# A decoder layer on one core: where the next quarter's input is loaded, normed and turned within the last steps of the MLP

## The chip, the cores and the metric

One core of one Trainium2 chip runs the whole kernel. The metric is device time in microseconds (us), the median of several runs. TensorE (PE) multiplies matrices out of SBUF into the eight PSUM banks; ScalarE (ACT) and VectorE (DVE) do the elementwise work; GpSimd (POOL) and SyncE (SP) here mostly issue DMA transfers. Each engine takes its own instructions in the order in which they are written and waits on semaphores for the others.

## The reference

One layer of a hybrid decoder, for a prompt of 2048 tokens and a sample group of 8 x 8 tokens, width 1024:

```
h = RMSNorm(x); z = h @ W_in                     # projections of all heads
x = x + W_out [ RMSNorm(attention) || RMSNorm(o * h_mlstm) ]
x = x + W_down relu(RMSNorm(x) W_up)^2           # W_up 1024 x 4096, W_down 4096 x 1024
y = RMSNorm(x)
```

All in float32. The change concerns the first line for a later part of the prompt (its RMSNorm, and the layout that W_in is multiplied with), which is computed during the third line of the part before.

## The kernel before

**Quarters.** The prompt is worked on in four quarters (`q` 0 to 3) of 512 tokens, four tiles (`j` 0 to 3) of 128 tokens each; the sample group joins in the last one. A quarter goes through units `u` of weights: 6 for the feature-major part of W_in, 4 for its token-major part, 4 for W_out, then 32 for the MLP, 46 in all (`UNITS`). Every matrix is held as a high part (rounded) and a low part (the rest), and each product is three matmuls: high by high, high by low, low by high. ScalarE makes high parts, VectorE low parts (`split_act`, `split_vec`, `high_form`, `low_form`); each makes at step `u` those of unit `u + 1`. So a step of TensorE waits for `w_split` or `f_split` of its unit.

**The MLP's order.** `MLP_ORDER` alternates half a chunk of W_up ("U") with half a chunk of W_down ("D"). The last steps of a quarter are:

| step | name in the code | TensorE's work |
|---|---|---|
| 41 | `UNITS - 5`, D | four tiles, 12 matmuls of 512 columns each |
| 42 | `UNITS - 4`, U | the last seven products of W_up (12 matmuls of 256 columns each) |
| 43 | `UNITS - 3`, D | four tiles, 12 matmuls of 512 columns each |
| 44 | `UNITS - 2`, D | four tiles |
| 45 | `UNITS - 1`, D | four tiles, the quarter's last |

A "U" step forms its result in the Strassen manner: seven products into PSUM banks 0 to 3 (`m_done` counts them), ScalarE's copy of the first (`cp_ok`), and seven sums by VectorE (`take_sum`, counted by `c_add`), with their scratch in the buffer `wide`. The seventh sum of step 42 is taken at the beginning of VectorE's step 43. `square_up` then squares the result, and `low_sum` makes its low part (`u_split`). A "D" step writes banks 4 to 7, and VectorE adds each tile to `x` as it is done (`dn_out`, `dn_read`).

**The work ahead.** For quarters 1 to 3 the input of W_in is made during these steps of the quarter before, two tiles at a time (`b` 0: tiles 0 and 1, `b` 1: tiles 2 and 3):

- `load_ahead(q, j)`, issued on ScalarE's queue: the tile from DRAM. Tiles 0 and 1 go into `PT`, which the sums of weights use until `f_split` is complete; tiles 2 and 3 into `t_plain`, which holds turned inputs of the seven products.
- `stats_ahead(q, b)`, ScalarE: squares with a row sum (L958), later the square root (L960). It waits first for all products of the quarter (`m_done`).
- `scale_ahead(q, b)`, VectorE: mean (L1799), reciprocal root, and the tiles times it in place (L1820).
- `turn_ahead(q, b)`, TensorE: sixteen transposes of 128 x 128 into banks 0 to 3 (L2523).
- `high_ahead(q, b)`, ScalarE (L1002), and `take_ahead(q, b)`, VectorE (L1846): high and low part into `a_hi` and `a_lo`, sixteen instructions each.

The next quarter's first matmul waits for all of `take_ahead`:

```
eng.wait_ge(nx_split.sem, nx_split.at(q, 2 * BLK))
```

ScalarE and VectorE do their parts at the end of a step; TensorE does `turn_ahead(q + 1, 0)` in step 43 and `turn_ahead(q + 1, 1)` in step 44, each ahead of the step's fourth tile.

Of the kernel before, what the change touches and what calls it, by code (L numbers as in the profile page):

```python
# [10 lines left out]
ACT = mybir.ActivationFunctionType  # L11
# [3 lines left out]
P = 128  # L15
D = 1024
# [20 lines left out]
TQ = SEQ // NQ  # L37
BLK = TQ // P
# [11 lines left out]
NC = FF // FC  # L50
U_F, U_T, U_O, U_M = 0, 6, 10, 14
UNITS = U_M + 4 * NC
# [46 lines left out]
N_SEVEN = sum(seven(u) is not None for u in range(UNITS))  # L99
# [94 lines left out]
def u_before(NN, c):  # L194

    return N_PLAIN * 2 * NN + 2 * (2 * c - N_PLAIN) if c else 0
# [12 lines left out]
def hymba_layer(nc, x_prompt, x_sample, cache_k_win, cache_v_win, state_C, state_n, state_m, rel_bias,  # L209
# [5 lines left out]
    with ctx:  # L215
# [202 lines left out]
        def xn_tile(j):  # L418
            return wide[:, 4 * (j % 2):4 * (j % 2) + 4, :].rearrange("p a b -> p (a b)")
# [130 lines left out]

        def ahead_tile(j):

            return PT[:, 2 * j:2 * j + 2, :].rearrange("p a b -> p (a b)") if j < 2 else t_plain[:, (j - 2) * D:(j - 1) * D]

        def spare():

            return t_plain[:, 0:D]
# [31 lines left out]
        def ahead(j):  # L589

            return P, j % 2, slice(j * P, (j + 1) * P)
# [221 lines left out]
        def _(eng):  # L813
# [128 lines left out]

            def load_ahead(q, j):

                if j < 2:
                    eng.wait_ge(f_split.sem, f_split.at(q - 1, 7 * N_SEVEN))
                else:
                    eng.wait_ge(m_done.sem, m_done.at(q - 1, 7 * N_SEVEN - 4))
                eng.dma_start(ahead_tile(j), x_prompt[0, bass.ds(q * TQ + j * P, P), :]).then_inc(nx_in[j // 2].sem, 16)

            def stats_ahead(q, b):

                eng.wait_ge(m_done.sem, m_done.at(q, 0))
                for j in (2 * b, 2 * b + 1):

                    eng.wait_ge(nx_in[b].sem, nx_in[b].at(q, 32))
                    eng.wait_ge(nx_ssq.sem, nx_ssq.at(q, j))
                    eng.activation(kk[:, :, P:P + TQ], ahead_tile(j).rearrange("p (r t) -> p r t", r=2), ACT.Square, accum_out=st[:, 224 + j:225 + j]).then_inc(nx_ssq.sem, 1)  # L958
                eng.wait_ge(nx_var.sem, nx_var.at(q, b + 1))
                eng.activation(ahead_stats(b, 2), ahead_stats(b, 1), ACT.Sqrt).then_inc(nx_root.sem, 1)  # L960

# [33 lines left out]
            def high_ahead(q, b):  # L995
                for j in (2 * b, 2 * b + 1):
                    R, _, cs = ahead(j)
                    for m in range(2):
                        n = 2 * j + m
                        eng.wait_ge(nx_turned.sem, nx_turned.at(q, n + 1))  # L1000
                        for k in range(4):
                            ins = eng.activation(a_hi[:, 4 * m + k, cs], ps[turned_bank(q, n)][:, k * R:(k + 1) * R], ACT.Copy, scale=gains[:, 0, 4 * m + k:4 * m + k + 1])  # L1002
                        ins.then_inc(nx_high.sem, 1)
# [15 lines left out]
            def quarter(q, last):  # L1019
# [229 lines left out]
                def step(u, kind, c, half):  # L1249
                    end = last and u == UNITS - 1  # L1250
                    nq, nu = (q, u + 1) if u + 1 < UNITS else (q + 1, 0)
                    before = u - 1 if u > U_M and seven(u - 1) is not None else None

                    def next_part(n):

                        if end:
                            return
                        if seven(nu) is None:
                            if n % 2 == 0:
                                split_act(eng, nq, last, nu, n // 2)  # L1260
                            return
                        for f in ((0, 1), (2,), (3, 4), (5, 6))[n]:
                            high_form(nq, nu, f)

                    if seven(u) is not None:
                        if seven(u) == 0:
                            t_high_part("T3")
                        if before is not None:
                            square_up(before, 1)
                        take_copy(u)  # L1270
                        next_part(0)
                        next_part(1)
                        if u == UNITS - 4 and not last:
                            for j in range(BLK):
                                load_ahead(q + 1, j)
                        next_part(2)
                        next_part(3)
                        square_up(u, 0)
                    elif kind == "U":
                        next_part(0)  # L1280
                        if half:
                            next_part(1)
                            plain_up(u)
                            next_part(2)
                            next_part(3)
                        else:
                            next_part(2)
                            t_high_part("T1")
                            t_high_part("T2")
                            plain_up(u)  # L1290
                            t_high_part("T4")
                    else:
                        if before is not None:
                            square_up(before, 1)
                        for n in range(4):
                            next_part(n)
                    if u == UNITS - 4 and not last:
                        stats_ahead(q + 1, 0)
                    if u == UNITS - 3 and not last:
                        stats_ahead(q + 1, 1)  # L1300
                        high_ahead(q + 1, 0)
                    if u == UNITS - 2 and not last:
                        high_ahead(q + 1, 1)

                mlp_walk(step)
# [103 lines left out]
        def _(eng):  # L1409
# [403 lines left out]
            def scale_ahead(q, b):  # L1813

                mean_ahead(q, b)
                root_ahead(q, b)
                y = ahead_stats(b, 2)
                eng.wait_ge(nx_vec.sem, nx_vec.at(q, 4 * b + 4))
                for n, j in enumerate((2 * b, 2 * b + 1)):
                    eng.tensor_scalar(ahead_tile(j), ahead_tile(j), y[:, n:n + 1], None, ALU.mult).then_inc(nx_normed.sem, 1)  # L1820
# [170 lines left out]
            def quarter(q, last):  # L1991
# [332 lines left out]
                def step(u, kind, c, half):  # L2324
# [85 lines left out]
                    if u == UNITS - 4 and not last:  # L2410
                        scale_ahead(q + 1, 0)
                    if u == UNITS - 3 and not last:
                        scale_ahead(q + 1, 1)
                        take_ahead(q + 1, 0)
                    if u == UNITS - 2 and not last:
                        take_ahead(q + 1, 1)

                mlp_walk(step)
# [42 lines left out]
        def _(eng):  # L2461
# [331 lines left out]
            def quarter(q, last):  # L2793
# [232 lines left out]
                    product(u, 6, ws, turned_part("T4"))  # L3026

                def step(u, kind, c, half):
                    if u == U_M:
                        return  # L3030
                    if seven(u) is not None:
                        seven_products(u)
                        return
                    unit_ready(q, u)
                    if kind == "U":
                        for n, (t, s) in enumerate(up_order(u, NN)):
                            o = half * 2 * NN + n
                            if o >= 4:
                                eng.wait_ge(up_read.sem, up_read.at(q, o - 3))
                            up_step(u, t, s, n).then_inc(up_out.sem, 1)  # L3040
                    else:
                        b = c % 2
                        eng.wait_ge(u_split.sem, u_split.at(q, u_before(NN, c + 1)))
                        for n, (j, R) in enumerate(down_tiles(last, u)):
                            o = 2 * NT * c + half * NT + n
                            if u == UNITS - 3 and n == 3 and not last:
                                eng.wait_ge(cp_ok.sem, cp_ok.at(q + 1, 0))
                                eng.wait_ge(c_add.sem, c_add.at(q + 1, 0))
                                turn_ahead(q + 1, 0)
                            if u == UNITS - 2 and n == 3 and not last:  # L3050
                                turn_ahead(q + 1, 1)
                            eng.wait_ge(dn_read.sem, dn_read.at(q, max(o - 3, 0)))
                            if j < BLK:
                                ins = gemm(ps[4 + o % 4][:, :], lambda k: (u_hi[b][:, k, j * P:j * P + P], u_lo[b][:, k, j * P:j * P + P]), lambda k: w_at(u, k, 0, 512), range(4))
                            else:
                                ins = gemm_both(ps[4 + o % 4][:, :], lambda k: u_hi[b][:, k, TQ:TMAX + NS], lambda k: w_at(u, k, 0, 512), range(4))
                            ins.then_inc(dn_out.sem, 1)
# [74 lines left out]
```

## Time and profile before

| | |
|---|---|
| median of 3 runs | 2347.6 us (2347.0 to 2349.15) |
| the profiled execution | 2347.0 us, span 2345.2 us |
| mean granted clock of TensorE | 0.997 of full speed |
| busy: TensorE | 2300.8 us, 98% |
| busy: VectorE | 1665.1 us, 71% |
| busy: ScalarE | 1104.1 us, 47% |

The span is what the profiler recorded on the core. A line of the order of time is: start, duration, engine, line of the kernel, operation, tile written and read, shapes, count; in brackets the idle time of the engine ahead of it and what ended it. Matmuls overlap, so their starts tell the pace and not their durations. A name such as `ps` or `x` stands for all buffers whose name begins so.

### The profile page before, as it was taken

The numbers are of one execution on the slowest core, as the hardware profiler recorded it, in microseconds if no ns is written. First come the engines' busy times: TensorE is split into PE (matmuls) and PEld (weight loads), VectorE is DVE, ScalarE is ACT, GpSimd is POOL, SyncE is SP. The second block draws the span as 40 slices with busy tenths as digits, with TensorE's granted clock in tenths as the row PEclk, the third lists the DMA queues.
The fourth block names the chain that finished last, engine by engine and source line by source line (L and its number), as shares of the span: only waits on it lengthen the run. The fifth ranks groups of instructions, "written<-read, shape, count | busy, mean of one in ns | idle before, by whom it ended". The sixth has DMA issues, their size and how long they took to land.

```text
span 2345.2 us, 37363 instructions
## 1 busy us (share of the span) xinstructions
PE 2300.8 (98%) x14430; PEld 2040.1 (87%) x14430; DVE 1665.1 (71%) x3597; ACT 1104.1 (47%) x2110; POOL 94.6 (4%) x161
## 2 busy tenths in 40 slices
PE   9999999999999999999999999999999999999998
PEld 8987899888897898898998788999878878989986
DVE  4478877777368877777456887777755788776775
ACT  4445544445345644455333554444534545444433
POOL 3000000000000000000000220000110000000000
PEclk9999999999999999999999999999999999999999
DMA  6212333234511232334521232333444112222222
GB/s 196 81 46 80 99 99 102 96 100 152 167 56 54 73 100 95 103 99 144 159 81 37 62 94 96 108 99 101 160 123 135 43 53 82 91 90 82 90 81 77
DMA packets 176652, 227.93 MB, mean 97 GB/s; under 512 B 15507, under 2 KB 126708, under 8 KB 176460
## 3 DMA queue, kind: packets, MB, share of 16 engines
q1 hardware_dynamic: 162636, 192.63, 26.4%
q10 hardware_dynamic: 6448, 19.40, 2.3%
q0 software_dynamic: 7392, 13.52, 2.0%
q8 instruction: 115, 1.88, 0.3%
q14 instruction: 61, 0.50, 0.1%
HBM read 214.13 MB, written 12.60 MB: 97 GB/s over the span
## 4 chain that ended last, share of the span: by engine, by line
PE 88%; DVE 8%; ACT 2%; issue 1%; DVEq 0%; ACTq 0%
PE ps L2470 18%; PE ps L2472 18%; PE ps L2471 18%; PE ps L2987 8%; PE ps L2988 8%; PE ps L2989 8%; PE ps L2481 2%; PE ps L2615 2%; PE ps L2595 1%; DVE w_lo L1417 1%; DVE a_lo L1456 1%; PE ps L2604 1%; PE ps L2661 1%; PE ps L2664 1%; DVE x_all L1456 1%
## 5 line engine op out<-in xcount | busy, mean ns | idle before, releaser
L2470 PE MATMUL ps<-w_hi,u_all 128*128 128x512 f32 x1024 | 403.1, 394 | 1.4 <-DVE w_lo L1417 1.4
L2472 PE MATMUL ps<-w_hi,u_all 128*128 128x512 f32 x1024 | 404.2, 395 | 0.0
L2471 PE MATMUL ps<-w_lo,u_all 128*128 128x512 f32 x1024 | 400.2, 391 | 0.0
L1456 DVE TENSOR_TENSOR x<-x,ps 128x512 f32<-128x512 f32 (+1 forms) x288 | 196.3, 684 | 135.1 <-PE ps L2472 117.4
L866 ACT ACTIVATE w_hi<-PT 128x512 fp32r<-128x512 f32 x224 | 128.4, 621 | 340.4 <-PE ps L2472 237.1
L2470 PE MATMUL ps<-w_hi,a_hi 128*128 128x290 f32 (+1 forms) x768 | 262.0, 341 | 1.3 <-DVE x L1456 0.9
L2987 PE MATMUL ps<-a_hi,w_hi 128*128 128x256 f32 (+1 forms) x896 | 255.5, 285 | 1.4 <-DVE wide L1456 1.4
L2988 PE MATMUL ps<-a_lo,w_hi 128*128 128x256 f32 (+1 forms) x896 | 255.8, 285 | 0.0
L2989 PE MATMUL ps<-a_hi,w_lo 128*128 128x256 f32 (+1 forms) x896 | 255.2, 285 | 0.0
L2471 PE MATMUL ps<-w_lo,a_hi 128*128 128x290 f32 (+1 forms) x768 | 252.6, 329 | 0.0
L2472 PE MATMUL ps<-w_hi,a_lo 128*128 128x290 f32 (+1 forms) x768 | 252.4, 329 | 0.0
L2472 PEld LDWEIGHTS ps<-w_hi,u_all 128*128 128x128 f32 x1024 | 192.1, 188 | 44.3
L2471 PEld LDWEIGHTS ps<-w_lo,u_all 128*128 128x128 f32 x1024 | 192.4, 188 | 43.0
L2470 PEld LDWEIGHTS ps<-w_hi,u_all 128*128 128x128 f32 x1024 | 192.3, 188 | 43.0 <-DVE w_lo L1417 2.7
L1456 DVE TENSOR_TENSOR wide<-ps,wide 128x256 f32<-128x256 f32 (+2 forms) x350 | 140.0, 415 | 112.8 <-PE ps L2989 110.9
L1417 DVE TENSOR_TENSOR w_lo<-w_raw,w_hi 128x1024 fp32r<-128x1024 f32 (+1 forms) x160 | 176.5, 1114 | 52.8 <-ACT w_hi L838 52.8
L2470 PE MATMUL ps<-a_hi,w_hi 128*128 128x512 f32 (+2 forms) x552 | 188.7, 342 | 12.2 <-DVE a_lo L1456 8.0
L1223 ACT ACTIVATE wide<-wide 128x512 f32<-128x512 f32 (+1 forms) x112 | 72.3, 645 | 254.7 <-DVE wide L1456 254.7
L2472 PE MATMUL ps<-a_hi,w_lo 128*128 128x512 f32 (+2 forms) x552 | 187.2, 339 | 0.0
L2471 PE MATMUL ps<-a_lo,w_hi 128*128 128x512 f32 (+2 forms) x552 | 186.9, 339 | 0.0
L2987 PEld LDWEIGHTS ps<-a_hi,w_hi 128*128 128x128 f32 x896 | 169.1, 189 | 4.4 <-DVE wide L1456 2.0
L2988 PEld LDWEIGHTS ps<-a_lo,w_hi 128*128 128x128 f32 x896 | 169.1, 189 | 2.4
(427 smaller groups left out, 4904.8 us busy)
## 6 DMA issues: line engine op xcount, KB each, us to landing
w_raw<-in_w_up_dram SPq DMA_DIRECT2D x128, 512.0 KB, 4.0
w_raw<-in_w_down_dram SPq DMA_DIRECT2D x128, 512.0 KB, 3.5
w_raw<-in_w_out_dram SPq DMA_DIRECT2D x32, 512.0 KB, 3.5
w_raw<-in_w_in_dram SPq DMA_DIRECT2D x24, 580.0 KB, 4.7
w_raw<-in_w_in_dram SPq DMA_DIRECT2D x22, 512.0 KB, 3.8
w_raw<-in_w_in_dram SPq DMA_DIRECT2D x32, 256.0 KB, 3.0
x<-in_x_prompt_dram ACTq DMA_DIRECT2D x9, 512.0 KB, 5.9
bias<-bias_rows POOLq DMA_DIRECT2D x32, 128.0 KB, 3.5
```

The source lines that it names most:

```text
L866: eng.activation(form_at(w_hi_all, u, f), form_src(q, u, name), ACT.Copy).then_inc(f_high.sem, 1)
L1223: eng.activation(c_at[phi], c_at[phi], ACT.Relu).then_inc(u_rel.sem, 1)
L1417: ins = eng.tensor_tensor(w_lo_all[:, to:to + b - a], src[:, a:b], w_hi_all[:, to:to + b - a].bitcast(F32), ALU.subtract)
L1456: return eng.tensor_tensor(out, a, b, op)
L2470: eng.matmul(out, lh, rh, start=(k == ks[0]), stop=False)
L2471: eng.matmul(out, lh, rl, start=False, stop=False)
L2472: ins = eng.matmul(out, ll, rh, start=False, stop=(k == last))
L2481: ins = eng.matmul(out, lhs(k), right, start=(k == ks[0] and part == 0), stop=(k == ks[-1] and part == 1))
L2615: ins = eng.matmul(values_at(g)[:, h, :], PT[:, 2 * g + half, h * P:(h + 1) * P], vv[:, j + half, g, :], start=(half == 0), stop=(half == 1))
L2987: eng.matmul(out, hi[:, k, :], rh, start=(k == 0), stop=False)
L2988: eng.matmul(out, hi[:, k, :], rl, start=False, stop=False)
L2989: ins = eng.matmul(out, lo[:, k, :], rh, start=False, stop=(k == 3))
```

## The change

Tiles 2 and 3 of the work ahead go into `wide` (`xn_tile`) and no longer into `t_plain`, so their load waits for the last reader of `wide`'s scratch (`u_split`). The loads of tiles 0 and 1 are issued at the end of ScalarE's step 41 and those of tiles 2 and 3 at the end of step 43, where all four were issued in the middle of step 42. The squares write their unused result into `t_plain` and no longer into `kk`. Stages of the second pair move one step back: squares and root, scaling, high part, low part. TensorE does both sets of transposes at the head of a step, ahead of its waits and tiles: those of the first pair in step 43, those of the second in step 45.

```diff
--- before.py
+++ after.py
@@ -550,7 +550,7 @@
 
         def ahead_tile(j):
 
-            return PT[:, 2 * j:2 * j + 2, :].rearrange("p a b -> p (a b)") if j < 2 else t_plain[:, (j - 2) * D:(j - 1) * D]
+            return PT[:, 2 * j:2 * j + 2, :].rearrange("p a b -> p (a b)") if j < 2 else xn_tile(j)
 
         def spare():
 
@@ -942,20 +942,21 @@
 
             def load_ahead(q, j):
 
+                _, slot, _ = ahead(j)
                 if j < 2:
                     eng.wait_ge(f_split.sem, f_split.at(q - 1, 7 * N_SEVEN))
                 else:
-                    eng.wait_ge(m_done.sem, m_done.at(q - 1, 7 * N_SEVEN - 4))
-                eng.dma_start(ahead_tile(j), x_prompt[0, bass.ds(q * TQ + j * P, P), :]).then_inc(nx_in[j // 2].sem, 16)
+                    eng.wait_ge(u_split.sem, u_split.at(q - 1, u_before(1, NC)))
+                eng.dma_start(ahead_tile(j), x_prompt[0, bass.ds(q * TQ + j * P, P), :]).then_inc(nx_in[slot].sem, 16)
 
             def stats_ahead(q, b):
 
                 eng.wait_ge(m_done.sem, m_done.at(q, 0))
                 for j in (2 * b, 2 * b + 1):
-
-                    eng.wait_ge(nx_in[b].sem, nx_in[b].at(q, 32))
+                    _, slot, _ = ahead(j)
+                    eng.wait_ge(nx_in[slot].sem, nx_in[slot].at(q, 16 * (j // 2 + 1)))
                     eng.wait_ge(nx_ssq.sem, nx_ssq.at(q, j))
-                    eng.activation(kk[:, :, P:P + TQ], ahead_tile(j).rearrange("p (r t) -> p r t", r=2), ACT.Square, accum_out=st[:, 224 + j:225 + j]).then_inc(nx_ssq.sem, 1)
+                    eng.activation(spare(), ahead_tile(j), ACT.Square, accum_out=st[:, 224 + j:225 + j]).then_inc(nx_ssq.sem, 1)
                 eng.wait_ge(nx_var.sem, nx_var.at(q, b + 1))
                 eng.activation(ahead_stats(b, 2), ahead_stats(b, 1), ACT.Sqrt).then_inc(nx_root.sem, 1)
 
@@ -1270,9 +1271,6 @@
                         take_copy(u)
                         next_part(0)
                         next_part(1)
-                        if u == UNITS - 4 and not last:
-                            for j in range(BLK):
-                                load_ahead(q + 1, j)
                         next_part(2)
                         next_part(3)
                         square_up(u, 0)
@@ -1294,12 +1292,18 @@
                             square_up(before, 1)
                         for n in range(4):
                             next_part(n)
+                    if u == UNITS - 5 and not last:
+                        load_ahead(q + 1, 0)
+                        load_ahead(q + 1, 1)
                     if u == UNITS - 4 and not last:
                         stats_ahead(q + 1, 0)
                     if u == UNITS - 3 and not last:
+                        high_ahead(q + 1, 0)
+                        load_ahead(q + 1, 2)
+                        load_ahead(q + 1, 3)
+                    if u == UNITS - 2 and not last:
                         stats_ahead(q + 1, 1)
-                        high_ahead(q + 1, 0)
-                    if u == UNITS - 2 and not last:
+                    if u == UNITS - 1 and not last:
                         high_ahead(q + 1, 1)
 
                 mlp_walk(step)
@@ -2410,9 +2414,10 @@
                     if u == UNITS - 4 and not last:
                         scale_ahead(q + 1, 0)
                     if u == UNITS - 3 and not last:
-                        scale_ahead(q + 1, 1)
                         take_ahead(q + 1, 0)
                     if u == UNITS - 2 and not last:
+                        scale_ahead(q + 1, 1)
+                    if u == UNITS - 1 and not last:
                         take_ahead(q + 1, 1)
 
                 mlp_walk(step)
@@ -3026,6 +3031,12 @@
                     product(u, 6, ws, turned_part("T4"))
 
                 def step(u, kind, c, half):
+                    if u == UNITS - 3 and not last:
+                        eng.wait_ge(cp_ok.sem, cp_ok.at(q + 1, 0))
+                        eng.wait_ge(c_add.sem, c_add.at(q + 1, 0))
+                        turn_ahead(q + 1, 0)
+                    if u == UNITS - 1 and not last:
+                        turn_ahead(q + 1, 1)
                     if u == U_M:
                         return
                     if seven(u) is not None:
@@ -3043,12 +3054,6 @@
                         eng.wait_ge(u_split.sem, u_split.at(q, u_before(NN, c + 1)))
                         for n, (j, R) in enumerate(down_tiles(last, u)):
                             o = 2 * NT * c + half * NT + n
-                            if u == UNITS - 3 and n == 3 and not last:
-                                eng.wait_ge(cp_ok.sem, cp_ok.at(q + 1, 0))
-                                eng.wait_ge(c_add.sem, c_add.at(q + 1, 0))
-                                turn_ahead(q + 1, 0)
-                            if u == UNITS - 2 and n == 3 and not last:
-                                turn_ahead(q + 1, 1)
                             eng.wait_ge(dn_read.sem, dn_read.at(q, max(o - 3, 0)))
                             if j < BLK:
                                 ins = gemm(ps[4 + o % 4][:, :], lambda k: (u_hi[b][:, k, j * P:j * P + P], u_lo[b][:, k, j * P:j * P + P]), lambda k: w_at(u, k, 0, 512), range(4))
```

## Rows read from the trace of the kernel before

**Rows 1.** The page: busy time of TensorE, and the chain that ended last, by engine.

```profile
PE 2300.8 (98%) x14430; PEld 2040.1 (87%) x14430; DVE 1665.1 (71%) x3597; ACT 1104.1 (47%) x2110; POOL 94.6 (4%) x161
...
PE 88%; DVE 8%; ACT 2%; issue 1%; DVEq 0%; ACTq 0%
```

**Rows 2.** One line's instructions: duration min/median/max, first and last start, forms.

```profile
L2523 PE MATMUL ps<-square,PT x48: 270/272/273, 545.3 to 1673.2; 128*128 128x128 f32 x48
```

**Rows 3.** Stretches: length, busy time (count) per engine, granted clock, DMA share, GB/s.

```profile
536.95:550.40 13.45, 13.02 (x66) 10.53 (x64) 7.38 (x15) 8.69 (x15) 4.93 (x8) 1.00 0.63 222
550.40:563.36 12.96, 12.96 (x65) 10.83 (x66) 11.49 (x30) 10.13 (x35) 0.00 (x0) 1.00 0.33 86
563.36:574.46 11.10, 11.10 (x50) 9.01 (x48) 8.98 (x22) 2.27 (x4) 0.00 (x0) 1.00 0.39 113
...
574.46:700.00 125.54, 125.38 (x802) 111.27 (x800) 67.10 (x201) 50.87 (x92) 4.14 (x8) 1.00 0.37 114
...
760.00:800.00 40.00, 36.18 (x220) 31.55 (x219) 35.70 (x65) 21.53 (x36) 0.00 (x0) 1.00 0.19 61
```

**Rows 4.** TensorE in order of time, 536.9 to 574.5 us.

```profile
536.95 0.39 PE L2470 MATMUL ps<-w_hi,u_all 128*128 128x512 f32 x1
...
545.27 1.91 PE L2523 MATMUL ps<-square,PT 128*128 128x128 f32 x16
546.94 0.48 PE L2470 MATMUL ps<-w_hi,u_all 128*128 128x512 f32 x1
...
550.40 0.50 PE L2470 MATMUL ps<-w_hi,u_all 128*128 128x512 f32 x1 [0.43 <-DVE w_lo L1417]
...
563.36 0.40 PE L2470 MATMUL ps<-w_hi,u_all 128*128 128x512 f32 x1
...
574.46 0.39 PE L2470 MATMUL ps<-a_hi,w_hi 128*128 128x512 f32 x1
```

**Rows 5.** ScalarE in order of time, 529 to 540 us.

```profile
529.23 0.90 ACTq L949 DMA_DIRECT2D PT<-in_x_prompt_dram  x2
...
537.14 1.06 ACT L958 ACTIVATE kk<-PT 128x1024 f32<-128x1024 f32 x1
...
539.77 0.20 ACT L960 ACTIVATE st<-st 128x2 f32<-128x2 f32 x1 [0.23 <-DVE st L1799]
```

**Rows 6.** VectorE in order of time, 539 to 569 us.

```profile
539.57 0.17 DVE L1799 TENSOR_SCALAR st<-st 128x2 f32<-128x2 f32 x1 [3.10 <-ACT kk L958]
...
540.80 1.42 DVE L1820 TENSOR_SCALAR PT<-PT,st 128x1024 f32<-128x1024 f32 x2
542.13 0.41 DVE L1456 TENSOR_TENSOR wide<-wide,ps 128x256 f32<-128x256 f32 x1
...
551.46 0.16 DVE L1799 TENSOR_SCALAR st<-st 128x2 f32<-128x2 f32 x1
...
552.68 0.75 DVE L1820 TENSOR_SCALAR t_plain<-t_plain,st 128x1024 f32<-128x1024 f32 x1
...
563.56 0.69 DVE L1456 TENSOR_TENSOR x<-x,ps 128x512 f32<-128x512 f32 x1 [1.26 <-PE ps L2472]
564.16 4.22 DVE L1846 SCALAR_TENSOR_TENSOR a_lo<-ps,gains,a_hi 128x128 fp32r<-128x128 f32 x16
```

**Rows 7.** DMA issues: queue, count, KB each, median us from issue to landing.

```profile
t_plain<-in_x_prompt_dram ACTq DMA_DIRECT2D x6, 512.0 KB, 8.3
```

**Rows 8.** Stretches of half a microsecond at changes of the granted clock, and the last matmul.

```profile
1742.50:1743.00 0.50, 0.50 (x12) 0.40 (x10) 0.47 (x3) 0.00 (x0) 0.00 (x0) 0.69 1.14 333
1749.00:1749.50 0.50, 0.50 (x2) 0.35 (x2) 0.00 (x0) 0.00 (x0) 0.00 (x0) 0.50 0.00 0
...
2334.11 0.40 PE L2472 MATMUL ps<-w_hi,u_all 128*128 128x512 f32 x1
...
2336.50:2337.00 0.50, 0.00 (x0) 0.00 (x0) 0.47 (x3) 0.42 (x1) 0.00 (x0) 0.61 0.00 0
```

**Rows 9.** TensorE in order of time, 1744 to 1750 us: first matmul and the thirteenth.

```profile
1744.25 0.79 PE L2470 MATMUL ps<-a_hi,w_hi 128*128 128x512 f32 x1
...
1749.54 0.40 PE L2470 MATMUL ps<-a_hi,w_hi 128*128 128x512 f32 x1
```

## The prediction

> **What bounds the kernel now.** I read the page's busy shares and the chain that ended last, then the stretches of one quarter's end, then each engine's instructions there in order of time. TensorE is busy 2300.8 of 2345.2 us and holds 88% of the chain [rows 1]: the time is TensorE's queue, and what the change is worth is read from the holes it closes or opens there. The edits touch only the last steps of a quarter that is not the last one, so they act at three places. The count bears that out: the transposes of L2523 out of PT are 48, sixteen at each of three ends, from 545.3 to 1673.2 us [rows 2]. The three ends repeat each other, so I work on the first and multiply by three.
>
> In it TensorE has no hole but one: the stretch of step 43 is busy 13.02 of 13.45 us, steps 44 and 45 are busy throughout [rows 3]. The hole is 0.43 us ahead of step 44's first matmul, named after the low part of the weights (L1417) [rows 4]. In order of time [rows 4]: step 43 begins at 536.95, its three tiles take 8.32 us (2.77 each), at 545.27 come the sixteen transposes for tiles 0 and 1 (1.67 us, until 546.94), then the fourth tile; step 44 begins at 550.40, step 45 at 563.36, the next quarter at 574.46. Step 45 is four tiles alone, 48 matmuls in 11.10 us: 0.231 us each.
>
> **Why those transposes cost nothing more today.** They stand ahead of the fourth tile, and their inputs are made while the first three tiles run. ScalarE's squares start at 537.14, since they wait for all products of the quarter, and its root is at 539.77 [rows 5]. VectorE has the mean at 539.57, scales tile 0 from 540.80, and only then, at 542.13 to 542.54, does the last sum out of the product banks (PS 0 to 3), which the transposes overwrite [rows 6]. TensorE asks at 545.27: 2.7 us to spare. For tiles 2 and 3 everything is ready before step 44 begins (scaling from 552.68 at the latest, for transposes near 558.8), and their low parts start at 564.16, ten microseconds before the next quarter [rows 6].
>
> **The change part by part.**
>
> *Transposes of tiles 0 and 1, from ahead of the fourth tile to the head of step 43.* They wait for the scaled tile and for the last sum. ScalarE's squares cannot start before the last product is done, so this chain now begins as TensorE runs dry. TensorE may go on at 542.54 plus some 0.1 for the hand-over: 5.7 us after 536.95. To this comes what the early loads do. ScalarE now waits, at the end of step 41, for the last low form (about 529.2), issues two loads at about 0.4 each [rows 5], and comes to its copy and to the splits of step 43 about 1.5 us later than now; VectorE's sums follow late, and of it I carry 0.2 us to the squares. It could be nothing, or 1.0. Taken: 5.9 us. Everything behind the transposes in TensorE's queue waits too, all of step 43. New length of step 43: 5.9 + 1.7 + 4 x 2.77 = 18.7 us against 13.45: **+5.2**. In this I count the gain: step 44's weights are split by about 552, before TensorE asks at 555.6, so the present hole goes.
>
> *Loads of tiles 2 and 3, behind the high parts of step 43, into `wide`.* ScalarE comes to those 16 copies behind step 44's splits, as now, and is done with them at about 550.6; the issue adds 0.9, the landing 8.3 [rows 7], two squares 2.4: ready at about 562.2. The mean is asked for at 567.5. Hidden, with 5.3 us to spare under step 44's tiles; if landing took double, 3 us a place would show. Taking the loads out of step 42 frees ScalarE's second split of step 43, which TensorE needs only after the new wait: nothing. The scratch of the squares (kk or t_plain) has the same shape: nothing.
>
> *Scaling of tiles 2 and 3, from the end of step 43 to the end of step 44; transposes to the head of step 45.* VectorE takes its steps in order, so the mean now stands behind the add of step 44's last tile. In the rows the add starts 0.2 after TensorE is through (563.56 against 563.36), the mean 0.6 later (as 564.16 behind 563.56), the first scaling 1.22 later (552.68 behind 551.46), and it takes 0.75 [rows 4, 6]; with 0.1 for the hand-over 2.9 us. The second tile's scaling is ready while the first is turned. What hid this was a whole step; now nothing does. Step 44 and the transposes: 11.1 + 2.9 + 1.7 = 15.7 against 12.96: **+2.7**. Bounds 2.2 (the first transposes at once) and 3.7 (all behind the second tile).
>
> *Low parts of tiles 2 and 3, from the end of step 44 to the end of step 45.* These 16 instructions take 4.22 us in all, between the last add of step 44 and the weights' split; now they follow the last add of step 45. The next quarter's first matmul waits for all of them. From TensorE's end: 0.2 + 0.6 + 4.2 + 0.1: **+5.1**. It is 0 only if VectorE could do them ahead of the add, which its order excludes. In return VectorE and ScalarE stand earlier against the next quarter's matmuls, but from 574.46 to 700 us TensorE is busy 125.38 of 125.54 us [rows 3], so nothing is bought.
>
> Without the clock: 5.2 + 2.7 + 5.1 = 13.0 us, three times: **+39**.
>
> *TensorE's clock.* It has two levels here. After the kernel's last matmul, which starts at 2334.11 and takes 0.40, the grant falls to 1.2 GHz within 2336.5 to 2337.0, some two microseconds into idleness. At 1742.7 it fell behind some five microseconds of small matmuls, and came back to 2.4 GHz near 1749.5 [rows 8]. There twelve matmuls of 512 columns took from 1744.25 to 1749.54 [rows 9], 5.29 us against 12 x 0.231 = 2.77: 2.5 us lost. The waits of 5.9 and 5.1 us are both longer than the idleness behind which the grant fell. Bounds for one fall: 0 (the clock stays, or is back before dense work) and 3.4, half of the 6.8 us that the low span lasted. Taken: 2.5 for each of the two long waits: 5.0 an end, **+15** in all. The middle wait of 2.9 us, with transposes behind it, I leave out of the sum and keep for the range.
>
> The Trainium skill (TensorE: Matmul & The Clock Gate, "What's actually happening") says that the throttled level is the default and that activity releases it; the trace's two levels agree. By the penalty under the same page's "Terms", throttled time times one minus the ratio, a fall like the one at 1742.7 would be an estimated 3.4 us, and this term 20 instead of 15.
>
> **The sum.** 2347.0 us is the profiled execution's own time (span 2345.2 and 1.8 around it), 0.6 below the median of the three. 2347.0 + 39 + 15 = **2401 us**, 2.3% slower.
>
> **The rivals.**
> 1. *The clock holds.* For it: nothing in these rows shows an idle stretch of this length in mid-kernel. Against: the fall behind the last matmul. 2347 + 39 = 2386.
> 2. *More falls, or dearer.* The middle wait and the transposes behind it bring a third fall: 2401 + 7.5 = 2409; with 3.4 for each of nine: 2347 + 39 + 31 = 2417.
> 3. *A late load.* ScalarE's new place of issue makes tiles 2 and 3 late for step 44's end. It decides once they take over 5.3 us longer to land than now; doubled landing gives 3.0 x 3: 2410.
> 4. *Nothing exposed.* The input chain would have to be through when TensorE comes to step 43. It starts at 537.14 and TensorE is there at 536.95, so this asks that the moved transposes don't in fact hold the queue. About 2346.
> 5. *Faster.* The calmer VectorE pays back in the next quarter. The densest place is 760 to 800 us, where TensorE is idle 3.8 of 40 us [rows 3]; three of those and the three holes of some 0.6 give at most 13: 2334. It decides only if rival 4 holds first, since VectorE's lead there must outweigh 13 us an end.
>
> **How the numbers follow.** The forecast 0.56, rival 1 0.16, rival 2 0.19, rival 3 0.04, rival 4 0.03, rival 5 0.02. The predicted time is the first's. The range goes from 2383 (no fall, and 1 us an end less than my chains) to 2418 (nine dear falls), and leaves out rivals 4 and 5, with some for sums beyond it. 0.2% (4.7 us) is about what a measurement of this kernel can tell from no change: faster 0.02, within it 0.03, slower 0.95.
>
> **What would show each step.** A hole of 5 to 6 us ahead of the sixteen transposes of PT, released by VectorE's last sum into `wide`; one of 2.5 to 3.5 us ahead of those of `wide`, released by VectorE's scaling; one near 5 us ahead of the next quarter's first matmul, released by L1846; the same three times. The granted clock at its lower level behind the first and the third, matmuls of 512 columns then 0.43 apart and not 0.23. The hole before step 44 gone. Wrong would be: the squares starting before the last product, low parts taken before step 45's last add, or a hole of the next quarter's first step that ScalarE or a DMA releases.

## The result, and the profile after

The changed kernel took 2405.3 us (median of 4 runs, 2403.4 to 2406.0), against 2348.4 for the kernel before (2347.0 to 2350.5): a ratio of 1.0241, interval 1.0223 to 1.0259. It is 2.4% slower; 2401 was forecast, within 2383 to 2418. The profiled execution took 2404.0 us around a span of 2402.2, which is 57.0 more than the span before.

The page of the kernel after, its busy times and its chain by engine:

```profile
span 2402.2 us, 37363 instructions
...
PE 2319.7 (97%) x14430; PEld 2057.7 (86%) x14430; DVE 1666.6 (69%) x3597; ACT 1104.4 (46%) x2110; POOL 93.7 (4%) x161
...
PE 87%; DVE 8%; ACT 2%; issue 2%; DMA 0%; ACTq 0%; DVEq 0%
```

The instructions are the same in number, and VectorE and ScalarE work as long as in [rows 1]. TensorE is busy 19 us longer, though it executes as many instructions: some of them became slower. The other 38 us are time in which it stands still. What it stands still for is in the waits of the kernel after (engine, line, releaser: total us, times, longest us):

```profile
PE ps L2528 <- DVE wide L1460: 17.3, 3, 5.9
PE ps L2475 <- DVE a_lo L1850: 14.7, 3, 4.9
PE ps L2528 <- DVE wide L1824: 8.0, 3, 2.7
```

These are the three waits, three times each, together 40.0 us. L2528 is the line of the transposes (L2523 before), L1850 that of the low parts (L1846), L1824 the scaling (L1820). In TensorE's order of time at the first end:

```profile
542.59 3.65 PE L2528 MATMUL ps<-square,PT 128*128 128x128 f32 x16 [5.73 <-DVE wide L1460]
545.89 0.78 PE L2475 MATMUL ps<-w_hi,u_all 128*128 128x512 f32 x1
546.46 0.63 PE L2476 MATMUL ps<-w_lo,u_all 128*128 128x512 f32 x1
```

Sixteen transposes that took 1.67 us in [rows 4] take 3.30, and the matmuls behind them start 0.43 apart instead of 0.23. The stretches of this end, split at TensorE's own marks (the wait with the transposes of tiles 0 and 1; steps 43 and 44; the transposes of tiles 2 and 3; step 45 with the last wait), answer to [rows 3]:

```profile
536.70:545.89 9.19, 3.46 (x19) 3.33 (x17) 3.03 (x9) 6.10 (x11) 4.47 (x8) 0.73 0.52 162
545.89:571.86 25.97, 23.30 (x98) 18.59 (x97) 16.47 (x37) 10.63 (x26) 0.00 (x0) 0.96 0.38 122
571.86:575.12 3.26, 3.26 (x16) 3.26 (x17) 1.74 (x2) 2.37 (x10) 0.00 (x0) 0.51 0.13 19
575.12:591.38 16.26, 11.34 (x50) 8.92 (x50) 8.08 (x22) 6.76 (x16) 0.00 (x0) 0.92 0.16 45
```

From the end of step 42 to the next quarter's first product this end is 54.68 us long; before it was 574.46 - 536.95 = 37.51. That is 17.2 us more, again 17.2 at the second end (1109.84 to 1164.71 against 1090.86 to 1128.51) and 18.3 at the third. So 52.6 of the 57.0 us are inside the three ends. Behind the first end, up to the next, the kernel is 2.1 us longer (591.38 to 1109.84 against 574.46 to 1090.86), behind the second 2.0: the slow beginning of the next quarter. Behind the third it is only 0.6 longer in all: there the profiled execution before has a fall of the clock at 1742.7 [rows 8] and the one after a shorter one near 2005.

Half-microsecond stretches of the same end show where the granted clock changes (the figure behind POOL's busy time): down in the first wait, down again in the middle one before its transposes begin, down in the last, and back in between:

```profile
540.50:541.00 0.50, 0.00 (x0) 0.00 (x0) 0.46 (x2) 0.00 (x0) 0.50 (x2) 0.93 0.67 205
541.00:541.50 0.50, 0.00 (x0) 0.00 (x0) 0.50 (x2) 0.00 (x0) 0.50 (x1) 0.50 0.88 229
547.50:548.00 0.50, 0.50 (x4) 0.35 (x2) 0.00 (x0) 0.50 (x3) 0.00 (x0) 0.74 0.29 74
571.50:572.00 0.50, 0.14 (x1) 0.14 (x2) 0.50 (x2) 0.50 (x1) 0.00 (x0) 0.65 0.00 0
575.00:575.50 0.50, 0.50 (x5) 0.46 (x4) 0.00 (x0) 0.50 (x3) 0.00 (x0) 0.94 0.75 178
588.50:589.00 0.50, 0.00 (x0) 0.00 (x0) 0.50 (x3) 0.50 (x2) 0.00 (x0) 0.72 0.00 0
595.50:596.00 0.50, 0.50 (x4) 0.41 (x3) 0.50 (x1) 0.00 (x0) 0.00 (x0) 0.96 0.91 293
```

### The profile page after: what moved, and what is told of

It reads as the page before. It is cut to its first block, busy times and chain, and to the rows that moved or that the text cites. A ratio compares the mean times of both kernels' runs of the same rounds, so it can differ in the third digit from the quotient of the medians.

```text
span 2402.2 us, 37363 instructions
## 1 busy us (share of the span) xinstructions
PE 2319.7 (97%) x14430; PEld 2057.7 (86%) x14430; DVE 1666.6 (69%) x3597; ACT 1104.4 (46%) x2110; POOL 93.7 (4%) x161
## 4 chain that ended last, share of the span: by engine, by line
PE 87%; DVE 8%; ACT 2%; issue 2%; DMA 0%; ACTq 0%; DVEq 0%
PE ps L2475 18%; PE ps L2477 18%; PE ps L2476 18%; PE ps L2992 7%; PE ps L2993 7%; PE ps L2994 7%; PE ps L2486 2%; PE ps L2620 2%; PE ps L2600 1%; PE ps L2528 1%; DVE a_lo L1460 1%; PE ps L2609 1%; PE ps L2666 1%; PE ps L2669 1%; DVE w_lo L1421 1%
```

## The experiments

| kernel | us (median) | ratio to the kernel before, interval |
|---|---|---|
| the change | 2405.3 | 1.0241 (1.0223 to 1.0259) |
| first_turn_back | 2383.4 | 1.0155 (1.0140 to 1.0170) |
| second_turn_later | 2394.0 | 1.0198 (1.0183 to 1.0213) |
| low_parts_early | 2387.9 | 1.0173 (1.0158 to 1.0188) |
| all_three_covered | 2350.6 | 1.0006 (0.9996 to 1.0015) |
| waits_filled | 2387.9 | 1.0171 (1.0156 to 1.0186) |
| middle_filled | 2402.9 | 1.0235 (1.0218 to 1.0252) |
| early_loads | 2348.7 | 1.0001 (0.9992 to 1.0010) |
| before_splits_first | 2348.0 | 0.9992 (0.9983 to 1.0001) |
| covered_splits_first | 2346.3 | 0.9994 (0.9985 to 1.0003) |

Each ratio is to executions of the kernel before made alongside: 2348.4 us is their median for the first row, 2346.7 for the next four, 2347.5 for the three after these and 2347.2 for the last two.

**One moved step undone at a time.** Do the three waits cost each by itself, or does one grow when another goes?

*first_turn_back*: TensorE's transposes of tiles 0 and 1 again ahead of step 43's fourth tile.

```diff
                 def step(u, kind, c, half):
-                    if u == UNITS - 3 and not last:
-                        eng.wait_ge(cp_ok.sem, cp_ok.at(q + 1, 0))
-                        eng.wait_ge(c_add.sem, c_add.at(q + 1, 0))
-                        turn_ahead(q + 1, 0)
...
                             o = 2 * NT * c + half * NT + n
+                            if u == UNITS - 3 and n == 3 and not last:
+                                eng.wait_ge(cp_ok.sem, cp_ok.at(q + 1, 0))
+                                eng.wait_ge(c_add.sem, c_add.at(q + 1, 0))
+                                turn_ahead(q + 1, 0)
```

> The changed kernel with one thing undone: the transposes of tiles 0 and 1 stand again ahead of the fourth tile of step 43. Theory A (the three waits are separate costs, each with its fall of the clock): the wait of 5.9 us goes at each end, with the 2.6 us that the clock cost there, and the hole of 0.5 us ahead of step 44 may come back. But step 44 then ends about 5.5 us earlier against ScalarE's squares of tiles 2 and 3, whose loads can only follow the high parts, so the middle wait should grow from 2.7 to between 3.2 and 4.5 us. Together 6 to 8 us an end: 2381 to 2387 us. Rival B (ScalarE and VectorE as a whole set the length of a quarter's end, so that a wait taken away comes back in the next place): the middle wait grows by 5 us and more, and the time stays above 2398.

Measured: 2383.4 us. TensorE in order of time in this kernel: the transposes fast and without a wait, the hole ahead of step 44 back, the middle wait unchanged with its slow transposes:

```profile
547.41 1.91 PE L2528 MATMUL ps<-square,PT 128*128 128x128 f32 x16
...
552.73 0.50 PE L2475 MATMUL ps<-w_hi,u_all 128*128 128x512 f32 x1 [0.63 <-DVE w_lo L1421]
...
566.76 3.53 PE L2528 MATMUL ps<-square,wide 128*128 128x128 f32 x16 [2.67 <-DVE wide L1824]
```

The first end is 47.23 us long instead of 54.68. The wait and its slow clock are a cost by themselves. One part of the expectation missed: the middle wait did not grow. The loads of tiles 2 and 3 took a median of 4.0 us to land in the changed kernel and 5.0 here, not the 8.3 of [rows 7], so the squares were done at 558.3, well ahead of the mean at 564.7.

*second_turn_later*: the transposes of tiles 2 and 3 ahead of step 45's third tile.

```diff
-                    if u == UNITS - 1 and not last:
-                        turn_ahead(q + 1, 1)
...
                             o = 2 * NT * c + half * NT + n
+                            if u == UNITS - 1 and n == 2 and not last:
+                                turn_ahead(q + 1, 1)
```

> The changed kernel with the transposes of tiles 2 and 3 ahead of the third tile of step 45 instead of ahead of its first; the scaling stays where the change put it. Theory A: the middle wait (2.7 us, 2.8 with the hand-over) goes and the fall of the clock behind it (1.6 us at two ends, 2.9 at the third), the last wait stays at 4.9: 4.4 us an end and a little more at the third, so 2391 to 2393 us. Rival B: the last wait grows by what the middle one loses: 2400 and more.

Measured: 2394.0 us, 1 us above the expectation. The first end is 50.18 us (4.5 less than after the change), the third 50.28 (5.5 less). The middle wait is gone and the transposes are fast; the last wait stays at 4.9 us:

```profile
577.26 1.91 PE L2528 MATMUL ps<-square,wide 128*128 128x128 f32 x16
...
589.64 0.80 PE L2475 MATMUL ps<-a_hi,w_hi 128*128 128x512 f32 x1 [4.92 <-DVE a_lo L1850]
```

*low_parts_early*: VectorE's low parts of tiles 2 and 3 behind the second add of step 45.

```diff
                             if n < 3:
                                 next_part(n + 2)
+                            if u == UNITS - 1 and n == 1 and not last:
+                                take_ahead(q + 1, 1)
...
-                    if u == UNITS - 1 and not last:
-                        take_ahead(q + 1, 1)
```

> The changed kernel with VectorE's low parts of tiles 2 and 3 between the second and the third add of step 45 instead of behind the fourth. Theory A: the last wait of 4.9 us goes, with 2.0 us of slow clock in the next quarter's first products: 7 us an end, 2384 to 2386 us. Rival B: the two late adds and the weights' splits behind them hold TensorE in steps 45 or in the next quarter, and less than half of it comes back: 2394 and more.

Measured: 2387.9 us, 2 above the upper end of what was expected. The first end is 49.73 us long, 4.95 less (4.85 and 5.07 at the others), and the next quarter begins at the full clock. Half a microsecond of the wait is left, since the low parts now stand behind the weights' split:

```profile
588.69 0.50 PE L2475 MATMUL ps<-a_hi,w_hi 128*128 128x512 f32 x1 [0.51 <-DVE a_lo L1850]
```

That the gain is smaller than expected goes with falls of the clock elsewhere: the profiled execution has four away from the ends, the one after the change has one, and each costs some 1.7 us (worked out in the last section).

*all_three_covered*: the three diffs together. The buffers, the early loads, the scratch of the squares and the later scaling stay as the change has them.

> All three of these together: the buffers, the early loads, the place of the loads and of the scaling stay as the change has them, and only TensorE's two sets of transposes and VectorE's low parts stand where other work covers them. Theory A: no wait is left and no fall of the clock at a quarter's end, except that a late square of tiles 2 and 3 can cost up to 1 us ahead of the third tile of step 45: 2346 to 2351 us, the kernel before within the noise. Rival B: 2360 and more.

Measured: ratio 1.0006, interval 0.9996 to 1.0015, so the kernel before again as far as can be told. Its first end is 37.71 us long (37.51 before), at the full clock, with one wait left, that of [rows 4]:

```profile
539.41:577.12 37.71, 37.08 (x178) 30.36 (x177) 27.94 (x66) 21.26 (x52) 4.47 (x8) 1.00 0.48 144
```

The loss belongs to the places of TensorE's two sets of transposes and of VectorE's low parts. What the rest of the change costs is at most the 0.15% of the interval. Undone one at a time, the three give back 21.9, 11.3 and 17.4 us, 50.6 together, against 54.7 at once; the profiled executions of the single versions have six falls of the clock away from the ends more than that of the change, which would be some 10 us, and this one three more, some 5.

**The clock by itself.** *waits_filled*: the three waits stay, but TensorE multiplies in them, 24, 11 and 20 matmuls with unused results.

```diff
+                    for n in range(count):
+                        k = n % 4
+                        eng.matmul(ps[4 + o % 4][:, :], u_hi[b][:, k, 0:P], w_at(u, k, 0, 512)[0], start=True, stop=True)
...
                     if u == UNITS - 3 and not last:
+                        keep_busy(u, 24)
...
                     if u == UNITS - 1 and not last:
+                        keep_busy(u, 11)
                         turn_ahead(q + 1, 1)
...
+                if q:
+                    unit_ready(q, 0)
+                    eng.wait_ge(dn_read.sem, dn_read.at(q, -3))
+                    for n in range(20):
+                        eng.matmul(ps[4][:, :], w_at(0, n % 4, 0, P)[0], u_views(False)[0][1][:, n % 4, 0:TQ], start=True, stop=True)
```

> The changed kernel with all three waits kept, but TensorE multiplies in them: 24 matmuls of 512 columns ahead of the first wait, 11 ahead of the middle one, 20 ahead of the last, at 0.231 us each 5.5, 2.5 and 4.6 us, into a bank that is written anew later. Their results are not used. The waits of 5.9, 2.8 and 5.1 us are the same length, so the order of the work and the end of each wait stay. If the clock is what costs above the waits, it stays at 2.4 GHz through the quarter's ends: 2348 + 3 x 13.0 = 2387 us, give or take 2. Rival (the time above the 39 us of waits is something else, slower transposes out of other buffers, say): 2400 and more.

Measured: 2387.9 us; 17.4 less than the change. Stretches of this kernel: the first wait, the transposes of tiles 2 and 3, the last wait. The clock is at its full level in all three, and the transposes take 1.73 us:

```profile
538.94:544.85 5.91, 5.76 (x27) 4.36 (x25) 2.68 (x8) 2.87 (x7) 4.49 (x8) 1.00 0.82 239
...
571.65:573.38 1.73, 1.73 (x17) 1.73 (x17) 1.73 (x2) 1.31 (x6) 0.00 (x0) 1.00 0.00 0
584.50:589.64 5.14, 4.82 (x22) 3.59 (x21) 4.88 (x18) 4.64 (x7) 0.00 (x0) 1.00 0.00 0
```

The ends are 50.70, 50.61 and 50.69 us long; the first is 13.2 more than before. So the waits alone are 13.2 us an end, and what stands above them is the clock: 13.3 us within the three ends of the change, and the slow beginnings behind them.

*middle_filled*: the same for the middle wait alone, `keep_busy(u, 11)`.

> The changed kernel with only the middle wait filled, by the same 11 matmuls. It tells what the middle wait's fall costs by itself, the one that the forecast left out: if the clock falls because of the middle wait, the transposes behind it take 1.7 instead of 3.3 us and the third end loses its longer slow span: 2405 less 1.6, 1.6 and 2.9, 2399 us. If the fall belongs to the transposes and not to the wait, it comes all the same: 2405.

Measured: 2402.9 us. The expectation of 2399 missed by 4, and the interval overlaps that of the change, so the timed runs don't tell the two apart. The profile does:

```profile
571.95 1.97 PE L2528 MATMUL ps<-square,wide 128*128 128x128 f32 x16
573.67 0.48 PE L2475 MATMUL ps<-w_hi,u_all 128*128 128x512 f32 x1
```

The transposes take 1.72 us, and the clock does not fall at any of the three middle waits. The ends are 1.56, 1.90 and 2.64 us shorter (53.12, 52.97 and 53.14), 6.1 together. The fall belongs to the wait: the same transposes behind a filled wait don't bring it. The profiled span is only 3.4 us shorter, and not 6.1: the quarter behind the first end is 2.1 us longer than after the change, with a fall near 807 that the other has not, and that behind the second 0.6.

**The parts that were costed at nothing.** *early_loads*: the kernel before, with the loads of tiles 0 and 1 at the end of step 41.

```diff
-                            for j in range(BLK):
+                            for j in (2, 3):
                                 load_ahead(q + 1, j)
...
+                    if u == UNITS - 5 and not last:
+                        load_ahead(q + 1, 0)
+                        load_ahead(q + 1, 1)
```

> The kernel before with one edit of the change: the loads of tiles 0 and 1 are issued at the end of ScalarE's step 41. The forecast took this to hold ScalarE's splits of step 43 by 1.5 us and to cost TensorE nothing by itself: 2348 us, within 0.1%, squares at most 0.2 us later. Rival: the later splits or sums hold one of the last products of step 42, 1 us and more an end, 2351 or above.

Measured: ratio 1.0001, interval 0.9992 to 1.0010. No cost that can be told; the ends are 37.72, 37.59 and 37.69 us long, against 37.51, 37.65 and 37.52.

**The hole that was there before.** ScalarE makes step 44's high parts ahead of `square_up(before, 1)` and not behind it; once on the kernel before, once on all_three_covered.

```diff
+                        early = u == UNITS - 3 and not last
+                        if early:
+                            for n in range(4):
+                                next_part(n)
                         if before is not None:
                             square_up(before, 1)
-                        for n in range(4):
+                        for n in range(0 if early else 4):
                             next_part(n)
```

> The kernel before with ScalarE's high parts for step 44 made in step 43 ahead of the squaring of step 42's last half and not behind it. ScalarE is idle there for 2.6 us while VectorE scales tiles 0 and 1, and VectorE's low parts for step 44 wait for these high parts. Theory A: the only hole of TensorE at a quarter's end (0.43, 0.56 and 0.45 us ahead of step 44) closes: 1.4 us in all, too little for the timed runs to tell (0.06%), but to be seen in the profile. Rival: the squaring comes later by nothing, since it waits for VectorE until then, but the low parts of it do, and the hole stays.

> The version in which all three moved steps are covered, with the same edit. Theory A: its holes of 0.63 us ahead of step 44 close; the time is that of the kernel before, 2346 to 2350 us, within 0.15% of it. What differs between executions of one kernel is then mostly how often the clock falls outside the quarters' ends.

Measured: 0.9992 (0.9983 to 1.0001) and 0.9994 (0.9985 to 1.0003). Neither can be told from the kernel before by its time. In the profile of before_splits_first the whole end is one stretch without idle time:

```profile
539.56:576.33 36.77, 36.77 (x179) 30.43 (x178) 27.84 (x66) 21.07 (x52) 4.93 (x8) 1.00 0.45 146
```

36.77 against 37.51 us, 36.81 against 37.65 and 36.78 against 37.52 at the others: 0.74 to 0.84 an end, more than the 0.43 to 0.56 of the hole itself, 2.3 us or 0.1% in all. The ends show this gain; the timed runs can't tell it from none, and the profiled span is 1.3 us longer than before, with four falls of the clock away from the ends against one.

## Why the prediction was right, and where it missed

**What bounds the kernel** held: the loss is holes in TensorE's queue and a slower TensorE behind them, at the three places that were named, each three times.

**The first wait**, forecast 5.9: TensorE comes to it at 536.70 and goes on at 542.59, 5.9 (5.8 and 6.1 at the other ends). The chain is the one forecast; VectorE in the kernel after, from the mean to the last sum:

```profile
539.42 0.17 DVE L1803 TENSOR_SCALAR st<-st 128x2 f32<-128x2 f32 x1 [3.19 <-ACT t_plain L959]
...
542.08 0.41 DVE L1460 TENSOR_TENSOR wide<-wide,ps 128x256 f32<-128x256 f32 x1
```

The squares start 0.31 behind the end of the products (537.01 against 536.70), 0.19 before [rows 4, 5]: 0.1 later, where 0.2 had been taken for the early loads. The hole ahead of step 44 went as said.

**The middle wait**, forecast 2.9: the last add of step 44 starts at 569.23, so TensorE was through at about 569.0, and goes on at 571.86: 2.8. **The last wait**, forecast 5.1: add at 586.50, low parts from 587.11, TensorE at 591.38, 5.1 behind its own end. In the rows each stage follows the add as it did in [rows 6]:

```profile
569.23 0.69 DVE L1460 TENSOR_TENSOR x<-x,ps 128x512 f32<-128x512 f32 x1 [2.08 <-PE ps L2477]
569.83 0.16 DVE L1803 TENSOR_SCALAR st<-st 128x2 f32<-128x2 f32 x1
...
571.05 1.42 DVE L1824 TENSOR_SCALAR wide<-wide,st 128x1024 f32<-128x1024 f32 x2
...
586.50 0.69 DVE L1460 TENSOR_TENSOR x<-x,ps 128x512 f32<-128x512 f32 x1 [2.09 <-PE ps L2477]
587.11 4.22 DVE L1850 SCALAR_TENSOR_TENSOR a_lo<-ps,gains,a_hi 128x128 fp32r<-128x128 f32 x16
```

Together 13.0 us an end were forecast for the waits less the hole; with the clock held, waits_filled shows 13.2. This part was right in its mechanism and in its size.

**The loads of tiles 2 and 3** were hidden, as said. Their squares were done at 562.5, where 562.2 had been worked out, but the way there was another. The tiles landed sooner (4.0 us and not 8.3), and ScalarE was held instead by the high parts of step 45, which wait for step 43's last tile and came at 558.20.

**The clock** is the step that missed in its count and in its size. The sum had two falls an end, at the long waits, of 2.5 us each: 15 us. The runs show three. At the first end they cost this. The first fall costs 2.6: transposes 1.6 longer and 0.9 on the matmuls behind. The middle one, which the sum had left out, costs 1.6 (2.9 at the third end), as the transposes behind it ran at the lower level. The last costs 2.0 in the next quarter's first products, from 591.38 until 595.5. That is 6.2 us an end against 5.0, and some 19 in the whole against 15: 13.3 within the ends, by which they are longer than in waits_filled, and 2.0 behind each. The timed runs put the clock's part at 2405.3 - 2387.9 = 17.4, and waits_filled has in its profiled execution two falls more away from the ends. So the term was too small by the third fall, some 6 us, and too large by 0.5 for each of the last ones; the forecast of 2401 is 4 short of 2405 for the most part by this. That 2.5 fits the first fall so closely is in part luck: the price was read from twelve matmuls of 512 columns, and what became slower here was mostly the transposes. Rival 2 had the third fall in it, at 2409, too dear by its price of 2.5.

**Nothing bought in the next quarter** held too: the quarters behind the first two ends are 2.1 and 2.0 us longer than before, by the slow clock at their beginning, and nothing came back later.

## What to carry to other kernels

Work done ahead for the next stage is free only while its result is ready before the engine that sets the time comes to it. Moving that engine's part from behind three tiles to the head of a step, or another engine's part from ahead of the last add to behind it, puts the whole chain on the path, though no instruction is added. Work out such a wait from the chain's own durations in the old trace: here that gave 13.0 us where 13.2 was measured. Then look at what stands behind each wait, because on TensorE a wait of 2.7 us already brought the lower clock, at each of the nine places where it was left empty, and the transposes behind it then took twice as long. In waits_filled, matmuls with unused results kept the clock through waits that stayed, which gave back 17.4 of 2405 us.

## What the runs showed of the hardware

Every profile here, that of the kernel before too, has one more hole of TensorE in each quarter, far from the ends: 2.0 us, until VectorE has made a low part. In all_three_covered, in all and at its first place:

```profile
PE ps L2475 <- DVE a_lo L1460: 7.9, 4, 2.0
...
235.74 0.39 PE L2475 MATMUL ps<-a_hi,w_hi 128*128 128x256 f32 x1 [1.98 <-DVE a_lo L1460]
```

The granted clock fell behind all four in this profile, 0.5 to 1.4 us after TensorE had gone on. In the stretches at the lower level TensorE has no idle time, so each costs half the time spent there, 1.7 us (for the first: 0.43 x 4.0, what the grant of 0.57 lacks to full):

```profile
236.00:240.00 4.00, 4.00 (x23) 4.00 (x23) 4.00 (x4) 1.38 (x2) 0.00 (x0) 0.57 0.43 121
792.50:796.50 4.00, 4.00 (x23) 4.00 (x22) 3.97 (x5) 1.06 (x1) 0.00 (x0) 0.57 0.62 185
1366.00:1369.50 3.50, 3.50 (x19) 3.50 (x18) 3.50 (x4) 0.89 (x2) 0.00 (x0) 0.51 0.46 140
1953.00:1957.00 4.00, 4.00 (x19) 4.00 (x18) 3.97 (x5) 1.27 (x1) 0.00 (x0) 0.57 0.60 179
```

Behind the same four holes of the kernel before it fell not once, and over the eleven profiles behind 24 of 44. So 2.0 us of idleness are enough in one execution and not in another; the middle wait of 2.7 us brought the fall at all nine places where it was left empty. What decides between them is open. The one fall of the kernel before, at 1742.7 [rows 8], is of another kind: TensorE is busy 6.44 of the 6.5 us ahead of it (1736.0 to 1742.5), at the end with matmuls of 32 columns. Six of the other profiles have a fall in that part too.

The falls go with the spread of the timed runs. Those of the kernel before lie between 2345.1 and 2352.5 us, and their mean granted clock is 0.998 in the two fastest (up to 2345.5) and 0.995 in all six above 2351. That the falls make the whole of this spread was not tried.
